# A hybrid attention, pooling and GLA layer: weight and constant loads reordered, the row norm power moved, the first x chunk in pieces

## The edit

Six edits. The loads of the first three `w_g` chunks are issued ahead of the 1 MB load of `w_iq`, and the seven constants are issued one by one between the other `w_g` loads. The first x chunk comes in four pieces of 256 columns (it was two of 512), each rounded and split as it lands. `w_a` chunk 0 is rounded by ScalarE and its rest made by DVE; both were GpSimd's. `norm_g` is loaded from ScalarE's queue. GpSimd splits six `w_v` chunks ahead of the row norm power and two behind it (it was none and eight). The first own weight chunk is rounded right after the indexer's queries, and the next two behind the first two score heads.

```
--- before.py
+++ after.py
@@ -56,6 +56,9 @@
 OWN_FIRST = [2 * s if s < T else 2 * T + 3 * (s - T) for s in range(SLOTS + 1)]
 assert NOWN == OWN_FIRST[SLOTS]
 RAW, RING, XRAW = 3, 3, 4
+FIRST = 4
+PIECES = [(0, n * S // FIRST, (n + 1) * S // FIRST) for n in range(FIRST)]
+PIECES += [(k, 512 * half, 512 * half + 512) for k in range(1, K) for half in range(2)]
 NORMS_IN = {1: (0, 1), 2: (2, 3), 4: (4, 5), 6: (6, 7)}
 NORM_AT = (4, 5, 7, 8, 12, 13, 16, 17)
 
@@ -237,6 +240,8 @@
 
         first_in, const_in, band_in, wpd_in, scale_in = (sem(n) for n in ("first_in", "const_in", "band_in", "wpd_in", "scale_in"))
         xT_in = [sem(f"xT_in{i}") for i in range(8)]
+        first_x = [sem(f"first_x{n}") for n in range(FIRST)]
+        w0_rounded, w0_split = sem("w0_rounded"), sem("w0_split")
         w_in = [sem(f"w_in{i}") for i in range(RAW)]
         xu_in = [sem(f"xu_in{i}") for i in range(XRAW)]
         iq_in, gv_in, res_in, out_out = (sem(n) for n in ("iq_in", "gv_in", "res_in", "out_out"))
@@ -296,12 +301,18 @@
         def own_width(m):
             return OWN_W[m // K]
 
+        def pieces(i):
+
+            return FIRST // 2 * (i + 1) if i < 2 else FIRST + i - 1
+
         @block.sync
         def _(sp):
             def load_w(i):
 
-                if i >= RAW:
-                    sp.wait_ge(w_ready, i - RAW + 1)
+                if i == RAW:
+                    sp.wait_ge(w0_split, 1)
+                elif i > RAW:
+                    sp.wait_ge(w_ready, i - RAW)
                 if i < NSHARED:
                     b, k = i // K, i % K
                     src = d[("w_a", "w_g", "w_v")[b]][:, k, :]
@@ -321,22 +332,27 @@
                 t, half = STATE_TILES[i % (T - 1)], i // (T - 1)
                 sp.dma_start(xu_raw[:, i % XRAW, :], d["x"][tiles(t), XW * half:XW * (half + 1)]).then_inc(xu_in[i % XRAW], 16)
 
-            sp.dma_start(norm_g[:, :], d["norm_g"]).then_inc(first_in, 16)
-            for k in range(K):
+            beside = ([("const", const[:, :])], [("w_gate", wg[GP:GP + RANK, :]), ("b_gate", wg[GP + RANK:GP + RANK + 1, :])],
+                      [("valid", valid[:, :])], [("qgain", qgain[:, :]), ("kgain", kgain[:, :])], [("gain_o", gain_o[:, :])])
+            load_w(0)
+            for n, (_, first, end) in enumerate(PIECES[:FIRST]):
+                sp.dma_start(x_raw[:, first // 512, first % 512:first % 512 + end - first],
+                             d["xT"][0:P, first:end]).then_inc(first_x[n], 16)
+            for k in range(1, K):
                 load_w(k)
                 for half in range(2):
                     i = 2 * k + half
                     if i >= 8:
-                        sp.wait_ge(hT_ready, i - 7)
+                        sp.wait_ge(hT_ready, pieces(i - 8))
                         sp.wait_ge(x_squared, i - 7)
                     sp.dma_start(x_raw[:, i % 8, :], d["xT"][k * P:(k + 1) * P, 512 * half:512 * half + 512]).then_inc(xT_in[i % 8], 16)
+            for i in range(K, K + RAW):
+                load_w(i)
             sp.dma_start(w_iq[:, :, :], d["w_iq"]).then_inc(iq_in, 16)
-            for i in range(K, 2 * K):
+            for i in range(K + RAW, 2 * K):
                 load_w(i)
-            for name, dst in (("const", const[:, :]), ("qgain", qgain[:, :]), ("kgain", kgain[:, :]), ("gain_o", gain_o[:, :]),
-                              ("w_gate", wg[GP:GP + RANK, :]), ("b_gate", wg[GP + RANK:GP + RANK + 1, :]),
-                              ("valid", valid[:, :])):
-                sp.dma_start(dst, d[name]).then_inc(const_in, 16)
+                for name, dst in beside[i - K - RAW]:
+                    sp.dma_start(dst, d[name]).then_inc(const_in, 16)
             for i in range(2 * K, 3 * K):
                 load_w(i)
             load_own(0, 3)
@@ -391,10 +407,15 @@
 
 
             for k in range(K):
-                pe.wait_ge(w_ready, k + 1)
+                if k == 0:
+                    pe.wait_ge(w0_split, 1)
+                else:
+                    pe.wait_ge(w_ready, k)
                 for t in range(T):
-                    if t % 4 == 0:
-                        pe.wait_ge(hT_ready, 2 * k + t // 4 + 1)
+                    if k == 0 and t % 2 == 0:
+                        pe.wait_ge(hT_ready, t // 2 + 1)
+                    elif t % 4 == 0:
+                        pe.wait_ge(hT_ready, pieces(2 * k + t // 4))
                     last = three(bank[t][:, 0:WA], hT_hi[:, k, tiles(t)], hT_lo[:, k, tiles(t)], wa_hi[:, k, :], wa_lo[:, k, :],
                                  k == 0, k == K - 1)
                     if k == K - 1:
@@ -434,7 +455,7 @@
                 if k == 0 and b >= 2:
 
                     pe.wait_ge(own_kept, b - 1)
-                pe.wait_ge(w_ready, NSHARED + m + 1)
+                pe.wait_ge(w_ready, NSHARED + m)
                 hi, lo = own_hi[m % RING], own_lo[m % RING]
                 last = three(bank[2 + b % 2][:, 0:OWN_W[b]], hT_hi[:, k, tiles(OWN)], hT_lo[:, k, tiles(OWN)],
                              hi[:, 0:OWN_W[b]], lo[:, 0:OWN_W[b]], k == 0, k == K - 1)
@@ -454,7 +475,7 @@
                 if s >= 2 and first == 0:
                     pe.wait_ge(b_kept, s - 1)
                 w_hi, w_lo = ((wg_hi, wg_lo), (wv_hi, wv_lo))[s // T]
-                pe.wait_ge(w_ready, (2 + s // T) * K)
+                pe.wait_ge(w_ready, (2 + s // T) * K - 1)
                 for k in range(first, end):
                     last = three(bank[s % 2][:, 0:WB], hT_hi[:, k, tiles(t)], hT_lo[:, k, tiles(t)], w_hi[:, k, :], w_lo[:, k, :],
                                  k == 0, k == K - 1)
@@ -755,26 +776,42 @@
             run = nc.scalar.activation
 
 
+            act.dma_start(norm_g[:, :], d["norm_g"]).then_inc(first_in, 16)
             run(rsum[:, 0:1], nc.const_aps.tensor(0.0, [P, 1]), ACT.Copy)
 
+            act.wait_ge(w_in[0], 16)
+            run(wa_hi[:, 0, :], raw[:, 0, 0:WA], ACT.Copy).then_inc(w0_rounded, 1)
             act.wait_ge(first_in, 16)
+            for n, (_, first, end) in enumerate(PIECES[:FIRST]):
+                act.wait_ge(first_x[n], 16)
+                run(hT_hi[:, 0, first:end], flat(x_raw[:, 0:2, :])[:, first:end], ACT.Copy, scale=norm_g[:, 0:1]).then_inc(hi_ready, 1)
             for i in range(2 * K):
                 k, cols = i // 2, slice(512 * (i % 2), 512 * (i % 2) + 512)
-                act.wait_ge(xT_in[i % 8], 16 * (i // 8 + 1))
-                run(hT_hi[:, k, cols], x_raw[:, i % 8, :], ACT.Copy, scale=norm_g[:, k:k + 1]).then_inc(hi_ready, 1)
+                if k:
+                    act.wait_ge(xT_in[i % 8], 16 if i < 10 else 32)
+                    run(hT_hi[:, k, cols], x_raw[:, i % 8, :], ACT.Copy, scale=norm_g[:, k:k + 1]).then_inc(hi_ready, 1)
                 if i >= 4:
                     act.wait_ge(sq_added, i - 1)
                 run(sq_sum[:, cols] if k == 0 else x_sq[:, i % 2, :], x_raw[:, i % 8, :], ACT.Square).then_inc(x_squared, 1)
 
             act.wait_ge(iq_in, 16)
-            act.wait_ge(hT_ready, 2 * K)
+            act.wait_ge(hT_ready, len(PIECES))
             act.wait_ge(sq_added, 2 * K)
             run(flat(wiq_hi[:, :, :]), flat(w_iq[:, :, :]), ACT.Copy).then_inc(wiq_rounded, 1)
+            def round_own(m):
+
+                if m >= RING:
+                    act.wait_ge(own_used, m - RING + 1)
+                else:
+                    act.wait_ge(wiq_split, 1)
+                i = NSHARED + m
+                act.wait_ge(w_in[i % RAW], 16 * (i // RAW + 1))
+                run(own_hi[m % RING][:, 0:own_width(m)], raw[:, i % RAW, 0:own_width(m)], ACT.Copy).then_inc(own_rounded, 1)
+
             act.wait_ge(rstd_ready, 1)
             for t in range(T):
                 act.wait_ge(a_made, t + 1)
                 run(a_tok[:, t, :], bank[t][:, 0:WA], ACT.Copy, scale=rstd[:, t:t + 1]).then_inc(a_kept, 1)
-
             r_own = rstd[:, OWN:OWN + 1]
             act.wait_ge(iq_made, 1)
             run(iq_tok[:, :], bank[0][:, 0:IH * IDIM], ACT.Copy, scale=r_own).then_inc(iq_kept, 1)
@@ -783,16 +820,7 @@
                 run(ik_hi[0:IDIM, 512 * half:512 * half + 512], bank[2 + half][0:IDIM, :], ACT.Copy).then_inc(ik_rounded, 1)
             act.wait_ge(iqT_made, 1)
             run(flat(iq_hi[0:IDIM, :, :]), bank[4][0:IDIM, :], ACT.Copy).then_inc(iq_rounded, 1)
-
-            def round_own(m):
-
-                if m >= RING:
-                    act.wait_ge(own_used, m - RING + 1)
-                else:
-                    act.wait_ge(iq_made, 1)
-                i = NSHARED + m
-                act.wait_ge(w_in[i % RAW], 16 * (i // RAW + 1))
-                run(own_hi[m % RING][:, 0:own_width(m)], raw[:, i % RAW, 0:own_width(m)], ACT.Copy).then_inc(own_rounded, 1)
+            round_own(0)
 
             act.wait_ge(a_kept, T)
             for h in range(IH):
@@ -801,8 +829,8 @@
                     act.wait_ge(dots_added, h - 1)
                 a = (6, 4)[h % 2]
```

(25 more changed lines are left out.)

## The computation

```
def hybrid_layer(x, ...):
    h = rms_norm(x, norm_g)
    proj = h @ w_in
    (aq, ak, av, az, iq, ik, iw, pu, pz, gq, gk, gv, gg, gz) = split_columns(proj)
    # A: 6 heads x 64; per query the 256 best keys of an indexer with 4 heads
    ya = sparse_attention(q, k, v, iq, ik, iw) * silu(az)
    # B: causal means over 2, 4, 8, 16 tokens, less the token itself
    yb = pool_mixer(pu, pool_w, pool_scale) * silu(pz)
    # C: gated linear attention, 4 heads, chunks of 64, cumulative log gates
    yc = rms_norm(gla_chunked(gq, gk, gv, glog), gla_out_gain) * silu(gz)
    return x + concatenate([ya, yb, yc]) @ w_out
```

## Baseline

| | |
|---|---|
| time, median of 3 runs | 243.75 us |
| profiled execution, its own time | 242.32 us |
| its span on the slowest core (core 5) | 240.6 us |
| spans of cores 0 to 7 | 234.7, 239.3, 240.6, 240.0, 234.5, 240.6, 234.9, 237.9 us |
| mean granted clock of cores 0 to 7 | 0.971, 0.957, 0.957, 0.956, 0.978, 0.936, 0.971, 0.964 |
| busy, PE / DVE / ACT / POOL | 225.4 (94%) / 181.9 (76%) / 123.2 (51%) / 174.5 us (73%) |

### Its profile

How to read it: one execution, slowest core, us unless ns; L and a number is a source line. 1 busy time by engine, 2 the same in 40 slices (tenths; PEclk the granted TensorE clock), 3 DMA queues, 4 the chain that set the end, 5 groups by cost and what they waited for, 6 DMA issues and landing times.

```text
span 240.6 us, 3768 instructions; the slowest of 8 cores (234.5 to 240.6 us)
## 1 busy us (share of the span) xinstructions
PE 225.4 (94%) x1325; PEld 199.4 (83%) x1325; DVE 181.9 (76%) x331; ACT 123.2 (51%) x233; POOL 174.5 (73%) x161
## 2 busy tenths in 40 slices
PE   7699999999999999999899999953999999999994
PEld 6488888999689899999789989943788888999773
DVE  0499996249999999999999999999459895551122
ACT  2665583054566776536583749960525464522210
POOL 1589559879986996999997877899999998000020
PEclk9889999999999999999999999996559999999999
DMA  5999823853543354232334532661783996011002
GB/s 110 278 319 236 263 76 77 143 153 90 131 114 94 104 147 103 80 96 78 103 105 157 143 98 68 109 216 31 233 204 107 256 264 221 0 33 57 0 0 87
DMA packets 16899, 31.18 MB, mean 130 GB/s; under 512 B 2401, under 2 KB 9074, under 8 KB 16626
## 3 DMA queue, kind: packets, MB, share of 16 engines
q1 hardware_dynamic: 16882, 30.96, 46.8%
HBM read 30.43 MB, written 0.52 MB: 129 GB/s over the span
## 4 chain that ended last, share of the span: by engine, by line
DVE 48%; PE 43%; issue 4%; DMA 2%; ACT 1%; SPq 0%; DVEq 0%; ACTq 0%
DVE relus L1068 17%; PE ps L382 9%; PE ps L383 8%; PE ps L384 8%; PE ps L675 5%; PE ps L654 4%; DVE a_tok L1075 3%; DVE cand L1088 3%; DVE ksq L1029 3%; DVE scores L1058 2%; DVE xu_lo L1141 2%; PE ps L718 2%; PE ps L644 2%; PE ps L677 2%; DMA x_raw<-in_xT 2%
## 5 line engine op out<-in xcount | busy, mean ns | idle before, releaser
L1252 POOL TENSOR_TENSOR own_lo<-raw,own_hi 128x384 fp32r<-128x384 f32 (+2 forms) x40 | 52.8, 1335 | 11.7 <-ACT own_hi L795 11.3
L1068 DVE TENSOR_SCALAR_CACHE_REDUCE relus<-scores,cand 128x1024 uint8<-128x1024 f32 x32 | 40.6, 1269 | 0.0
L795 ACT ACTIVATE own_hi<-raw 128x384 fp32r<-128x384 f32 (+2 forms) x40 | 22.9, 579 | 14.0 <-PE ps L384 8.0
L675 PE MATMUL ps<-kd,xu_hi 128*128 128x384 f32 x56 | 21.2, 429 | 6.5 <-DVE xu_lo L1141 6.3
L382 PE MATMUL ps<-wa_hi,hT_hi 128*128 128x468 f32 x64 | 24.7, 385 | 1.9 <-DVE hT_lo L1012 1.9
L383 PE MATMUL ps<-wa_lo,hT_hi 128*128 128x468 f32 x64 | 24.8, 387 | 0.0
L384 PE MATMUL ps<-wa_hi,hT_lo 128*128 128x468 f32 x64 | 24.6, 384 | 0.0
L1141 DVE SCALAR_TENSOR_TENSOR xu_lo<-xu_raw,rstd,xu_hi 128x512 fp32r<-128x512 f32 x14 | 18.9, 1357 | 5.7 <-ACT xu_hi L846 5.7
L1012 DVE SCALAR_TENSOR_TENSOR hT_lo<-x_raw,norm_g,hT_hi 128x512 fp32r<-128x512 f32 x16 | 15.0, 936 | 8.3 <-ACT hT_hi L764 8.3
L1361 POOL TENSOR_TENSOR wo_lo<-wo_raw,wo_hi 128x1024 fp32r<-128x1024 f32 x8 | 20.4, 2545 | 0.7
L382 PE MATMUL ps<-wg_hi,hT_hi 128*128 128x288 f32 x64 | 19.3, 301 | 0.3 <-PE ps L384 0.2
(11 more groups left out here) (240 smaller groups left out, 675.1 us busy)
## 6 DMA issues: line engine op xcount, KB each, us to landing
x_raw<-in_xT SPq DMA_DIRECT2D x16, 256.0 KB, 5.5
raw<-in_w_own SPq DMA_DIRECT2D x16, 256.0 KB, 2.7
wo_raw<-in_w_out SPq DMA_DIRECT2D x8, 512.0 KB, 5.4
xu_raw<-in_x SPq DMA_DIRECT2D x14, 256.0 KB, 5.6
raw<-in_w_a SPq DMA_DIRECT2D x8, 234.0 KB, 4.8
raw<-in_w_own SPq DMA_DIRECT2D x8, 224.0 KB, 2.7
raw<-in_w_own SPq DMA_DIRECT2D x8, 192.0 KB, 2.5
raw<-in_w_gv SPq DMA_DIRECT2D x8, 192.0 KB, 2.5
```

The costliest lines, as they stand in the source:

```text
L675: mm(bank[c][:, 0:2 * GKW], xu_hi[:, i % 2, tiles(c)], flat(kd[:, t, :, :]), start=first, stop=final, skip_group_check=True)
L795: run(own_hi[m % RING][:, 0:own_width(m)], raw[:, i % RAW, 0:own_width(m)], ACT.Copy).then_inc(own_rounded, 1)
L1068: link(vec.tensor_scalar(out=seen[:, 0:S], in0=scores[:, :], scalar1=threshold, scalar2=None, op0=op, op1=ALU.add, accum_out=cnt[:, :]))
L1252: gp.tensor_tensor(own_lo[m % RING][:, 0:width], raw[:, (NSHARED + m) % RAW, 0:width], own_hi[m % RING][:, 0:width].bitcast(F32), ALU.subt ...
```

## Expected

DVE's stretch from the first kept token tile to the state stage, which waits through ScalarE's copies for GpSimd's power, was taken to set the order. 243.75 + 4.4 - 1.4 gave about 246.7 us; predicted 246.5, range 241.5 to 250.5.

## On the chip

The kernel now needs 2.6% more time.

The kernel after takes 249.37 us (median of 4 runs, 248.9 to 250.07) against 243.56 us for the kernel before, run beside it (4 runs, 242.17 to 244.51). The ratio is 1.0261, with a 95% interval of 1.0206 to 1.0316: it is 5.8 us slower.

A forecast was written before the change was run, and what follows sets the result against it.

The forecast's parts named there:

- DVE's stretch behind the power sets the time: From first kept token tile to state stage, DVE sets the order, 90% busy or more in nearly every slice, 50 to 165 us.
- the power would start at 51.5 to 52.5 us: Row norm power on GpSimd starts 4 to 5 us later than 47.57 us, delaying tile copies, key squares and DVE's stretch.
- The end of w_g: On GpSimd, w_g splits start at about 28.5 instead of 32.59 us and end at 44 to 45 instead of 47.57 us.
- The splits beside DVE's work: More w_g splits on GpSimd run beside DVE's, where a chunk takes 2.05 instead of 1.28 us.
- Six w_v chunks in 7.6 us: Ahead of the power on GpSimd, six w_v chunks at 1.27 us each take 7.6 us together.
- The 1.4 us taken back: Subtracted in the sum; gains named were 1.3 us from TensorE's earlier start and about 1 us of own_lo stalls.
- The way to a faster time: Late power delays TensorE, so no xu_lo wait or low clock after 170 us; about 241 us. Faster by over 0.5%: 0.18.
- A 1.3 us earlier start: First x chunk in four pieces starts TensorE about 2 us earlier, counted as 1.3 us at the phase's end.

## Review

### Why the direction was right and the size was half of what was measured

The forecast was 246.5 us, about 3 us slower than before; measured were 249.37 us, 5.8 us slower.

**The main cause: the row norm power starts 6.8 us later.** DVE's work waits for ScalarE's copies of the token tiles, and these for that power on GpSimd. In the profiled runs it starts at 54.9 us in the mean of the 8 cores, against 48.0 us before, because six w_v chunks are split ahead of it on GpSimd. With the power put back ahead of them, and all else of the change kept, the kernel took 243.84 us (0.9987 of before, 0.9937 to 1.0037) instead of 249.37. With the power behind three chunks it took 246.73 us (ratio 1.0100), and moving the power alone, in the kernel before, took 256.02 us (ratio 1.0466).

**That DVE's stretch behind the power sets the time: right.** At the end of this stretch DVE makes the first `xu_lo`, the rest of an x chunk for the state stage. Over the six kernels that were profiled, with the power in three places and the loads in several orders, the first xu_lo starts 115 to 118 us behind the power, though the power itself moves from 47.1 to 60.9 us. DVE is full in nearly every slice of that stretch, so its end moves with its start.

**That the power would start at 51.5 to 52.5 us, 4.4 us late in the sum: this step failed, and it is the mis-sized term.** It started at 54.9 us in the mean of the cores, 6.8 us late. It was added up from two parts: the end of the w_g splits at 44 to 45 us, and six w_v chunks of 1.27 us, 7.6 us together. In the mean of the cores w_g gave way to w_v at 46.3 us, 1.8 us later than the middle of what was said, and the six chunks took 8.6 us, 1.0 us more.

**The end of w_g.** On core 5 it came at 46.67 us, 0.9 us earlier than before instead of 2.5 to 3.5. The first split started at 28.65 us, as said (28.5). What had been left out is a wait for a load. Only three w_g chunks are ahead of the 1 MB load of w_iq. That load was issued at 28.0 us and landed 8.0 us later; the fourth w_g chunk was issued at 30.3 us, and GpSimd waited 2.06 us for it, until 36.45 us:

```profile
27.98 0.43 SPq L351 DMA_DIRECT2D w_iq<-in_w_iq  x1
30.32 0.33 SPq L322 DMA_DIRECT2D raw<-in_w_g  x1
36.45 0.65 POOL L1280 TENSOR_SCALAR wg_hi<-raw 128x288 fp32r<-128x288 f32 x1 [2.06 <-DMA raw<-in_w_g]
```

Less this wait w_g would end at 44.6 us, an estimate from 46.67 and 2.06. Over the 8 cores the waits for loads behind the first w_g split and ahead of the power add up to 0.32 to 2.75 us, 1.6 us in the mean. That the large load is what held the fourth chunk up is read from these times, and was not tried apart.

**The splits beside DVE's work: counted, and rightly so.** A w_g chunk takes 2.05 us while DVE is at work on x and 1.28 us alone, and the forecast had allowed for that: without the wait the eight chunks took 16.0 us, within the 15.5 to 16.5 us that it implied. The longest split, 2.47 us instead of 0.43, is no news of the change either. It stands beside DVE's wiq_lo (42.97 to 45.53 us) in the kernel after, at 43.35 us, and in the kernel before just so:

```profile
41.69 2.47 POOL L1245 TENSOR_SCALAR wg_hi<-raw 128x288 fp32r<-128x288 f32 x1
41.31 2.56 DVE L1021 TENSOR_TENSOR wiq_lo<-w_iq,wiq_hi 128x2048 fp32r<-128x2048 f32 x1 [2.06 <-ACT wiq_hi L772]
```

The Trainium skill, SBUF — State Buffer, section "Who interferes with whom", states that a DVE instruction with two SBUF inputs contends with a GpSimd instruction that reads SBUF; by that rule an earlier start beside DVE's work is worth less than its length, and both pairs of rows agree.

**Six w_v chunks in 7.6 us: right on core 5, short on most others.** There they took 7.76 us, from 46.67 to 54.43 us; over the 8 cores it was 7.7 to 9.8 us. On cores 0 and 4 w_g did end at 44.2 and 43.9 us, as forecast, but then the 2.47 us split beside wiq_lo was the first w_v_hi, and the six chunks took 9.8 and 9.7 us. On cores 2, 3, 6 and 7 GpSimd waited 0.4 to 1.1 us for w_v loads.

**The 1.4 us taken back: partly spent where nothing waits.** Two gains stood behind it, 1.3 us from an earlier start of TensorE and about 1 us of TensorE's waits for own_lo (the rests of the own tile's weight chunks); why their sum counted as 1.4 us was not said. The early start came about: the instruction that makes the input of the power starts at 45.45 us instead of 46.71 on core 5, 1.3 us earlier, the size I had given. But with GpSimd busy until 54.43 us it bought nothing. The waits for own_lo did go (3.3 to 4.3 us on cores 0, 4 and 6 before, none of them is left after), but those three were the fastest cores, at 234.5 to 234.9 us. Power later by 6.8 us and time longer by 5.8 us leaves 1.0 us for all that was given back. The sum was 4.4 less 1.4, 3.0 us; measured were 6.8 less 1.0.

**The way to a faster time did not open.** The forecast gave a chance to a faster kernel: a late TensorE would no longer wait for xu_lo and would keep its clock behind 170 us. TensorE waits for xu_lo on all 8 cores after the change, 3.7 to 6.5 us, and all 8 have the low clock from 170 to 185 us, so the cores that ended at 234.5 to 234.9 us now end at 244 to 246. The windows of core 5, kernel after (columns: stretch, its length, busy us and instructions of TensorE, weight loads, DVE, ScalarE, GpSimd; granted clock; DMA share; GB/s):

```profile
50.00:56.00 6.00, 0.00 (x0) 0.00 (x0) 0.00 (x0) 0.00 (x0) 5.70 (x8) 0.81 0.60 110
56.00:60.00 4.00, 3.17 (x15) 3.17 (x16) 3.12 (x5) 3.88 (x8) 3.64 (x7) 0.50 0.27 83
60.00:66.00 6.00, 6.00 (x44) 5.74 (x44) 5.60 (x10) 2.97 (x7) 1.02 (x1) 0.95 0.20 55
170.00:185.00 15.00, 13.40 (x40) 10.77 (x41) 8.66 (x14) 4.46 (x6) 14.38 (x12) 0.50 0.65 191
185.00:200.00 15.00, 15.00 (x101) 13.57 (x100) 13.26 (x20) 8.84 (x16) 14.67 (x9) 0.94 0.65 177
```

core 5 of the kernel with the power put back, which ended at 234.4 us:

```profile
170.00:185.00 15.00, 14.40 (x91) 11.98 (x90) 13.64 (x20) 8.21 (x13) 14.47 (x12) 1.00 0.87 290
185.00:200.00 15.00, 15.00 (x108) 13.57 (x107) 12.48 (x21) 8.31 (x16) 14.75 (x8) 1.00 0.65 209
```

and core 5 of the kernel before:

```profile
170.00:185.00 15.00, 15.00 (x56) 11.91 (x56) 7.95 (x11) 6.85 (x11) 14.30 (x15) 0.62 0.72 214
```

In the kernel after TensorE did nothing from 50 to 56 us, and its clock fell to half of full speed, 1.2 of 2.4 GHz, for 56 to 60 us; it fell again behind the 6.4 us wait for xu_lo, and there 40 matmuls were done in 15 us instead of 91. The Trainium skill, TensorE: Matmul & The Clock Gate, section "What's actually happening", says that the default state is throttled and activity releases it; both falls stand behind a wait of TensorE, which agrees. A long wait is not needed for such a fall: core 5 of the kernel before waited 1.3 us for xu_lo, and its clock was 0.62 from 170 to 185 us.

### What to carry to other kernels

Before work is put ahead of a short operation on a busy engine, ask what hangs on that operation, not how busy the engine is: here 1.66 us on GpSimd released 116 us of DVE work, and each microsecond of delay was nearly a microsecond of time. Moving work into an engine's idle gap saves less than the gap when the next load is issued behind a large one (a wait of 2.06 us here) and when its instructions take longer beside another engine's (2.05 us a chunk instead of 1.28). And an edit that reorders an engine's work also moves which loads it waits for: with the power moved alone the kernel was 11.5 us slower, and of the 12.9 us by which the power came later 2.1 to 6.3 us, by core, were a wait for the first w_v load.

### What was not expected

- **Load order mattered only once the power stood behind w_v.** With the power late, the new order of the loads was worth 1.6% against the old one, w_iq ahead of all w_g chunks and the constants behind them (ratio to the kernel before 1.0425 with the old order, 1.0261 with the new one). That is about 4 us: with the old order GpSimd on core 4 waited 5.4 us for w_g and 3.7 us for w_v. With the power first, the whole change less its late power was worth nothing (0.9987); the load order alone was not tried there.
- **A 1.3 us earlier start vanished.** With the power first it starts 0.9 us earlier than before (47.1 against 48.0 us), but xu_lo starts 1.1 us later. TensorE waits 1.6 to 2.2 us for iq_lo there, where before it was 1.3 us or less, and its granted clock is 0.50 at 62 to 68 us on all 8 cores, where before only core 5 had that (cores 0 and 4 had 0.72 and 0.78, the others 1.00). Whether the wait or the clock eats the gain was not tried.
- **The end of a core may hang on its clock too.** On core 5 of the kernel after, a wait of 6.4 us for xu_lo is followed by 15 us at half clock. With the power put back the same core has 1.8 us of such waits, keeps its full clock and ends 11.1 us earlier (234.4 against 245.5 us). The first xu_lo starts 6.8 us earlier there (163.77 against 170.54 us); the other 4.3 us lie behind it. But the wait alone does not decide it: core 5 of the kernel before waited only 1.3 us for xu_lo, had the low clock (0.62) in 170 to 185 us and ended at 240.6 us, where core 0, whose xu_lo starts 1.0 us earlier, kept its full clock and ended at 234.7 us. That the clock is what these differences are was not tried apart.
